# A third table of places, small constants first, and a norm pass between two evictions

## The diff under test

It has three parts. The table `MOVES` is replaced by another for nearly every kind of item, and the entries of `mr` and `mz` are gone, so these two stay where `schedule()` puts them. In the first unit's norm, tile i's first transpose half, the squares of tile i+1, tile i's second half and the scaling of tile i+1 now alternate. At the start, SyncE's queue sends `pcol`, `cf` and the sinks ahead of the first tile of x, and the bfloat16 constants and `eye` get a semaphore of their own, on which TensorE alone waits.

```diff
--- before.py
+++ after.py
@@ -316,49 +316,46 @@
 
 
 MOVES = {
-    "lo": "7 -2<< 0<< 10 0 11 -2<< -2> 0<",
...
-    "nx": "0 -3 -2 -2>> -2 0 -12 0",
-    "na": "0 0 0 0 2 0> -1 0 -1 3> 0 0 2 0 -1 -1 -1 0 -1 1 -1 0 -8 -1 1 1 0 0",
-    "nb": "0 0 0 0 2 -1 0 0 -3 1> -1 0 2 0> 0 0 -1 -2 -2 0 0 0 -2 -1< 0>> -1> -1 -1<<",
...
-    "ac": "6 8 0 9 6 7",
-    "sg": "0 0< -1 0 2 0 0 0 0 0 0 -1>> 0 0> -1 0 0 -1 -2 0 0 -1 -2 0",
-    "lp": "-7 -14 -9 4< 4 -3<",
...
-    "mr": "2",
-    "mz": "0<",
-    "bl": "-2",
+    "lo": "11 -2< 0<< 13 0 11< -2<< 0 -1",
...
+    "nx": "-2 -3 0 0 -2 4 -13 -4<",
+    "na": "4< 0 4 0 2> 0 -2 0 -1 3 0 0 2 0 0 -1 0<< 1 -1>> 0< 0 -1 -10 -1> 1 1< 0>> 0",
+    "nb": "2 2 3 0 2 0 0 0 -3 1 -1 1 2< 0 0 -1 -1>> -1 -2 0>> -1 0 -4 -1< 0 -1 0 0",
...
+    "ac": "4 9 0 10 7 1",
+    "sg": "0 0 0<< 5 2 3 1 2 0 0>> 0 0 0 -1 0 0 1 0 0 -1 0 -1 -1 0",
+    "lp": "-14< -10 -12 0 -5 7",
...
+    "bl": "0<<",
     "bh": "2",
 }
 
@@ -404,11 +401,14 @@
             n0, ns = b0 - 22, 5
         for i in range(ntile(u) + 1):
             if u == 0:
+                if i:
+                    put(-1, "nt", u, i - 1, 0)
                 if i < ntile(u):
                     put(-1, "na", u, i)
+                if i:
+                    put(-1, "nt", u, i - 1, 1)
+                if i < ntile(u):
                     put(-1, "nb", u, i)
-                    for h in range(2):
-                        put(-1, "nt", u, i, h)
             elif i < ntile(u):
                 if i == 0:
                     put(n0 - 4, "nx", u)
@@ -646,7 +646,7 @@
     p_pl, v_pl, g_pl = sig("pe_pool"), sig("dve_pool"), sig("pool_pool")
     p_sg, v_sg, g_sg = sig("pe_sgu"), sig("dve_sgu"), sig("pool_sgu")
     v_out, g_out = sig("dve_out"), sig("pool_out")
-    d_cst, d_small = sig("dma_const", 16), sig("dma_small", 16)
+    d_cst, d_cb, d_small = sig("dma_const", 16), sig("dma_const_bf16", 16), sig("dma_small", 16)
     d_x0 = [sig("dma_x_first%d" % i, 16) for i in range(4)]
     d_alibi = sig("dma_alibi", 16)
     d_x, d_sgub = [sig("dma_x%d" % i, 16) for i in range(4)], sig("dma_sgub", 16)
@@ -789,7 +789,7 @@
 
     def pe_prog(q):
         e = q.e
-        q.wait_ge(d_cst, "cb")
+        q.wait_ge(d_cb, "eye")
         q.wait_ge(v_set, "all")
         q.wait_ge(g_set, "all")
         for it in SCHED:
@@ -1876,13 +1876,15 @@
     def sp_prog(q):
         e = q.e
         lo = CB["E"][0]
-        e.dma_start(out=xtile(0, 0), in_=x_d[0:128, :]).then_inc(*d_x0[0].hit((0, 0)))
-        for nm, o_, i_ in (("cf", cf[:], cf_d[:, :]), ("pcol", pcol[:], pcol_d[:, :]), ("cb", cb[:, 0:lo], cb_d[:, 0:lo]),
-                           ("eye", eye, eye_d[:, :])):
+        for nm, o_, i_ in (("pcol", pcol[:], pcol_d[:, :]), ("cf", cf[:], cf_d[:, :])):
             e.dma_start(out=o_, in_=i_).then_inc(*d_cst.hit(nm))
         e.dma_start(out=es[:, :], in_=sink_d[0:1, :].partition_broadcast(128)).then_inc(*d_cst.hit("sink"))
-        for nm in ("cb", "cf", "pcol", "eye"):
+        for nm in ("cf", "pcol"):
             d_cst.mark(nm)
+        e.dma_start(out=xtile(0, 0), in_=x_d[0:128, :]).then_inc(*d_x0[0].hit((0, 0)))
+        e.dma_start(out=cb[:, 0:lo], in_=cb_d[:, 0:lo]).then_inc(*d_cb.hit("cb"))
+        e.dma_start(out=eye, in_=eye_d[:, :]).then_inc(*d_cb.hit("eye"))
+        d_cb.mark("cb")
         for i in range(1, 4):
             e.dma_start(out=xtile(0, i), in_=x_d[i * 128:(i + 1) * 128, :]).then_inc(*d_x0[i].hit((0, i)))
         e.dma_start(out=cb[:, lo:lo + 2048], in_=cb_d[:, lo:lo + 2048]).then_inc(*d_alibi.hit("E"))
```

## The computation

```python
def hybrid_layer(x, pre_w, post_w, w_in, ...):
    h = rms_norm(x, pre_w)
    proj = h @ w_in                       # 2048 -> 6016 columns
    za, zb, zc, zd, gate = jnp.split(proj, SPLITS, axis=-1)
    ya = rwkv7_mixer(token_shift(za, mu), ...)    # delta-rule state, 8 heads of 64
    yb = swa_sink_attention(zb, sinks)            # window 128, 8 query heads
    yc = pool_mixer(zc, pool_w, pool_scale)       # windows 2, 4, 8, 16
    yd = spatial_gating(zd, ...)                  # lower-triangular 128 x 128
    y = jnp.concatenate([ya, yb, yc, yd], axis=-1) * jax.nn.silu(gate)
    return x + rms_norm(y @ w_out, post_w)
```

## The kernel as it stood

| | |
|---|---|
| time, median of 3 | 2080.83 us (2076.67 to 2108.11) |
| profiled execution, its own time | 2065.75 us |
| its span, slowest core | 2064.2 us (cores 2036.6 to 2064.2) |
| granted TensorE clock, share of full speed | 0.964 to 0.970 |
| TensorE matmul busy | 1744.8 us (85%) |
| VectorE busy | 1092.9 us (53%) |
| ScalarE busy | 980.5 us (48%) |
| GpSimd busy | 572.0 us (28%) |

### One profiled run, no edit

How to read it: one execution, slowest core, us unless ns; L and a number is a source line. 1 busy time by engine, 2 the same in 40 slices (tenths; PEclk the granted TensorE clock), 3 DMA queues, 4 the chain that set the end, 5 groups by cost and what they waited for, 6 DMA issues and landing times.

```text
span 2064.2 us, 51537 instructions; the slowest of 8 cores (2036.6 to 2064.2 us)
## 1 busy us (share of the span) xinstructions
PE 1744.8 (85%) x19177; PEld 950.3 (46%) x19452; DVE 1092.9 (53%) x1944; ACT 980.5 (48%) x1758; POOL 572.0 (28%) x900
## 2 busy tenths in 40 slices
PE   3788898588888889888978898799789779889997
PEld 2345444244444445445534454355536656345443
DVE  2354554545246545565657556566644455764453
ACT  3454465332257733545666335356634465533541
POOL 3321323200123310122156215443431332310230
PEclk9999999899999999999999999899989999999999
DMA  9999949958975795697278857954654974383344
GB/s 218 208 232 220 212 130 174 153 160 200 195 235 146 176 209 124 208 231 236 75 205 189 180 149 209 235 148 114 226 190 138 308 249 143 117 274 104 118 164 184
DMA packets 95907, 381.12 MB, mean 185 GB/s; under 512 B 12096, under 2 KB 12736, under 8 KB 93248
## 3 DMA queue, kind: packets, MB, share of 16 engines
q1 hardware_dynamic: 71120, 254.46, 39.5%
q0 software_dynamic: 24544, 123.35, 31.2%
HBM read 401.49 MB, written 93.32 MB: 240 GB/s over the span
## 4 chain that ended last, share of the span: by engine, by line
PE 56%; DMA 12%; issue 11%; ACT 9%; DVE 8%; POOL 3%; another core or an unknown queue 1%; DVEq 0%; SPq 0%; ACTq 0%; POOLq 0%
PE dense L850 25%; PE dense L845 12%; PE solve L876 8%; PE dense L847 3%; PE comm L876 3%; DMA sb_wbuf<-w_in_p 3%; DMA sb_wbuf<-wsc_O 2%; PE comm L806 1%; DMA out<-sb_xt 1%; DMA sb_xt<-x 1%; DMA wsc_GA<-sb_wbuf 1%; ACT L222 1%; DVE sb_tpb L1414 1%; DVE sb_PR L1439 1%; DMA sb_xt<-x_scratch_a 1%
## 5 line engine op out<-in xcount | busy, mean ns | idle before, releaser
L850 PE MATMUL dense<-sb_hT,sb_wbuf 128*128 128x512 bf16 (+3 forms) x4440 | 949.0, 362 | 80.3 <-DVE sb_vS L1391 17.4
L850 PEld LDWEIGHTS dense<-sb_hT,sb_wbuf 128*128 128x128 bf16 x4608 | 426.5, 100 | 483.8 <-issue 118.8
L845 PE MATMUL dense<-sb_wbuf,sb_yT 128*128 128x512 bf16 x1337 | 321.3, 388 | 41.6 <-DMA sb_wbuf<-wsc_O 22.2
L845 PEld LDWEIGHTS dense<-sb_wbuf,sb_yT 128*128 128x128 bf16 x1408 | 130.5, 99 | 185.9 <-issue 47.6
L1439 DVE TENSOR_TENSOR sb_PR<-solve,sb_cb 128x512 bf16<-128x512 f32 x256 | 163.1, 681 | 54.7 <-PE solve L876 54.6
L876 PE MATMUL solve<-sb_PR 64*64 64x64 bf16 (+2 forms) x5632 | 146.2, 199 | 43.1 <-ACT sb_PR L1235 16.9
L1171 ACT ACTIVATE dense<-dense 128x512 f32<-128x512 f32 x88 | 51.2, 582 | 265.3 <-DVE sb_hT L1397 260.9
L1801 POOL TENSOR_TENSOR sb_Hf<-sb_hs,sb_sC 128x256 f32<-128x256 f32 x64 | 44.6, 697 | 471.9 <-DVE sb_hs L1473 471.6
L876 PEld LDWEIGHTS solve<-sb_PR 64*64 64x64 bf16 x5632 | 126.5, 109 | 103.7 <-issue 102.7
L222 ACT ACT_TABLE_LOAD x118 | 151.4, 1283 | 3.1 <-PEq L525 1.1
L1229 ACT CAST sb_PR<-solve 128x512 bf16<-128x512 f32 x160 | 93.7, 586 | 118.5 <-PE solve L876 112.2
(11 more groups left out here) (225 smaller groups left out, 2537.9 us busy)
## 6 DMA issues: line engine op xcount, KB each, us to landing
sb_wbuf<-wsc_O SPq DMA_DIRECT2D x80, 512.0 KB
sb_wbuf<-wsc_A SPq DMA_DIRECT2D x76, 512.0 KB
sb_wbuf<-w_in_p POOLq DMA_DIRECT2D x47, 512.0 KB, 17.2
wsc_O<-w_out_p POOLq DMA_DIRECT2D x32, 512.0 KB, 12.2
sb_xt<-x SPq DMA_DIRECT2D x24, 512.0 KB, 9.1
sb_wbuf<-wsc_C SPq DMA_DIRECT2D x20, 512.0 KB
sb_wbuf<-wsc_X SPq DMA_DIRECT2D x17, 512.0 KB
sb_wbuf<-wsc_GA SPq DMA_DIRECT2D x16, 512.0 KB
```

The lines of the kernel that those rows point to most:

```text
L845: mm = e.matmul(P[:, :], lhsT=yT[:, k, c * 128:(c + 1) * 128], rhs=wide(k), start=s_, stop=t_)
L850: mm = e.matmul(P[:, 0:m], lhsT=wt[:, k, :], rhs=hh[:, k, tn - m:tn], start=s_, stop=t_)
```

## On the chip

Slower: a run takes 1.6% more time than it did.

The changed kernel took 2112.47 us in the median, against 2079.62 us before: ratio 1.0156, 95% interval 1.0122 to 1.0190. Timed twice more in later sessions beside the kernel before, it came to 1.0081 (1.0044 to 1.0118) and 1.0089 (1.0048 to 1.0130). It is slower in all three, by 17 to 32 us; the first session is the highest and its interval doesn't meet that of the second. Ratios are of undisturbed executions alone, leaving out those in which one die showed a lower clock and took longer; the first ratio rests on three such executions of each kernel, the later ones on six or more.

What follows compares the result with a forecast made beforehand. The prediction took the first unit as bound by weight transfers and stores, not TensorE's start; 2 us from the opening plus 6 us from the table made 8 us, 2080.8 to 2073 us, range 2045 to 2095.

Steps and rivals of the forecast that it cites:

- The opening's gain: First unit's norm and start: three rounds each about 1.1 us shorter, constants sent first 1 to 2 us, 4 to 5 us in all.
- That little of it is kept: First unit, bound by weight transfers and full DMA engines: only 1 to 3 us of the opening reach the end.
- The table's term: New places in all nine units: a sixth of 56.5 us of TensorE's waits recovered, 9 us, less 3 us, so 6 us.
- new collisions: Reordered work on every engine in all nine units: gives back about 3 us of the 9 us recovered.
- The way to the other side: Moved items come late for a bound transfer, the 16.1 us output-weight wait appears once more, and the kernel takes 2097 us.

## Review

### Why the prediction was wrong

The prediction was 2073 us, 8 us faster, with a range to 2095. Measured were 2112 us, 32 us slower than before, and 17 to 19 us slower when timed twice again. The main cause is the new table of places, not the opening: with the whole old table put back and the opening as changed, the kernel took 0.9982 of the time before (0.9943 to 1.0020), against 1.0081 to 1.0156 as changed.

**The opening's gain: right.** The prediction read that moving the 0.20 us sum of squares between VectorE's two evictions shortens each of three rounds by 1.1 us, and that constants sent first give 1 to 2 us more, 4 to 5 in all. The round fell from 5.8 to 4.7 us, the first squares start 2.3 us earlier on the median core (10.3 us for 12.6), and the first projection chunk 5 us earlier.

**That little of it is kept: right.** The reasoning was that the first unit is bound by weight transfers and DMA engines that are full from 10 us on. The engines' share was 0.99 and 1.03 in the stretches it named, though 0.86 in 20 to 30 us between them. With the opening alone the lead of 5 us was 0.4 us at chunk GA 0 (the 16th of the first unit's 47 projection chunks), 111 us in. The whole time had no measurable difference (0.9982, 0.9943 to 1.0020), so the 1 to 3 us that the prediction carried to the end are neither shown nor excluded.

**The table's term, 6 us less: the step that failed.** The prediction took a sixth of three groups of TensorE's waits, 56.5 us, as recoverable, less 3 us for new collisions. Nothing in the profile of before said what share a reordering would recover, and the price of collisions was not read from any queue. Nothing was recovered in sum: the same three groups, behind output weights, VectorE's evictions and ScalarE's copies for the solve, are 55.8 us in the changed kernel, on the slowest core of each profile. The largest group of before, behind ScalarE's scaled tiles of the norm, wasn't among them; it fell from 44.7 to 32.5 us, and the kernel was slower all the same. In its place the table cost about 21 us in the two later timings (0.9982 to 1.0081 and 1.0089) and 36 us in the first. The two halves add up: the new places in the first unit alone, with the opening, gave 1.0036, that is 0.0054 or 11 us over the opening alone; the new places after the first unit alone gave 1.0019, 0.0037 or 8 us over it. Together with the opening's 0.9982 that is 1.0073, against 1.0081. Each of these ratios has an interval of 0.3 to 0.5% either way, so the split is a best value, not a sharp one.

**What the first unit's half is.** GpSimd's queue holds both the loads of weight buffers, each behind the store that frees the buffer, and small steps that the other engines need. In the changed kernel the next unit's 1 MB tile of x is sent ahead of the last weight-buffer store of the chunks just before GA 0. The store lands 24.4 us after its issue (the median of its group's seven stores is 12.7), GpSimd waits 13.5 us for it, and the token-shift copy behind that wait holds VectorE, and so TensorE for 10.9 us; TensorE's clock was granted at 0.51 of full speed over the 10 us from 120 us. The kernel before has late stores as well, 24.4 and 22.8 us, but they are the next two behind the tile, and TensorE's waits beside GpSimd's wait for them were 2.4 and 2.5 us. On every core, in three profiles, the chunk GA 0 took 12.2 to 16.4 us instead of 3 to 4. With the one entry put back it took 3.5 us, and the ratio fell from 1.0081 to 1.0044 and from 1.0089 to 1.0048, about 8 us, where the intervals overlap. With the copies moved ahead of the wait the stall left this chunk too (3.5 to 5.2 us), though the slowest store still took 22.9 us. So the mechanism of this stall is shown.

**Why it isn't the whole story.** The same entry changed alone in the kernel before made the same late store (24.1 us) and a chunk of 9 to 12 us, and the whole time stayed at 0.9996 (0.9963 to 1.0029). And with the entry put back the nine chunks from GA 0 to GC 0 still took 56 us for 47.8 (61 to 63 as changed). GpSimd waits 10.9 us for a store there, and 10.4 us in the kernel before. The last head pair's state preparation stands behind that wait in both, and VectorE waits 7.2 and 5.2 us for it. What differs is what TensorE has to do meanwhile: before it ran a projection chunk and transposes, with waits of 2.4 and 2.5 us, and in the new order its solve step waits 4.4 us. Which entries of the table make these 8 us wasn't isolated.

**The other half, after the first unit.** The new places do give what the prediction hoped for, in one stage: the rest of unit 8, from its 26th chunk on, takes 109 to 111 us in every kernel that has them and 121 to 122 in every one that doesn't. They lose it elsewhere: the stage from unit 5 to the first chunks of unit 8 takes 550 to 560 us (547.7 before, 544 to 547 in other kernels with the old places). Units 3 and 4 take 405 to 414 us (402.9 before, 403 to 408 with the old ones), where the two groups overlap. Which items lose it wasn't isolated.

**The way to the other side: the wait came, and the time fits only by luck.** The prediction gave 2097 us as the time of the slower case, through one more wait of 16.1 us for output weights. The first timing, 2112 us, is past it; that the later ones, 2090 and 2091 us, are near it is luck, as this wait doesn't explain them. That wait did come: with the new later places the second unit's first output chunk took over 12 us on 4 to 6 of 8 cores, with the old ones on none. But from the start of that chunk to the third group of output chunks the median lag against the kernel before changed by -8 to +6 us, with both signs among the changed kernel's own profiles, so it explains no steady part.

**What stays open.** Why the first session gave 1.0156. Its profile had the slower second die (median core 55.7 us behind before, first die 10.9); the second and third profiles of the same kernel had 12.9 and 7.4 us for the second die and 3.4 and 17.6 us for the first. No experiment separates the kernel from the session or the chip there.

### What to carry to other kernels

When items are reordered on in-order queues, list the long waits of each queue (here GpSimd's 10 to 13 us for stores) and ask what stands behind each in the new order; a busy share or a table of TensorE's waits doesn't show it. In a stage bound by transfers, send what frees a buffer ahead of a large load that nobody needs yet; here that took the 11 us stall away, and some 8 us from the whole time, with overlapping intervals. And judge a broad reordering by the start times of the same chunks in both traces: a gain of 12 us in one stage and losses in others look like one small number in the total.

### What the runs showed of the hardware that was not expected

A 512 KB store sent 3 us behind a 1 MB load on the same queue took 24.4 us to land where the median of it and the six stores ahead of it was 12.7 us, and 24.1 us when only that order was changed in the older kernel. The four stores after it took 25.3 to 25.8 us each. In the 10 us in which TensorE stood until 126.97 us and restarted its clock was granted at 0.51. And ratios of one kernel in different sessions, 1.0156 and 1.0081, with intervals that don't meet, show that here an interval of one session didn't cover the next; the first rests on three executions.
